# Column-tiled sums of squares of x, and a decode batch with copies of its own, in a two-layer hybrid decoder step

## The diff under test

The squares of x: feature block k goes with a 128x32 matrix of minus ones into the 32 PSUM partitions from 32 (k % 4), so that four blocks stand beside each other. ScalarE then copies the four partial sums to SBUF (step "part"), and one more matmul with the 128x128 minus ones adds them and spreads the sum (step "all_x"). The decode batch has copies of its keys, values and queries (own_k, own_v, q9), and its tiles lie in the banks Z[2] and Z[3]; unit 0 of the next pair no longer waits for it, unit 1 still waits for its last step, and the first keys' weigh step waits only for the third of the values that it reads. The constant matrix 1/256 of the layer norm is replaced by the minus ones with a scale afterwards, and the constants are fewer. The planner gets other costs, ranks by step, a term for VectorE and GpSimd holding their shared port, a term of 0.09 us where TensorE changes its tiling, and other orders of the projections and gates; so the order of steps changes on every engine.

```diff
-BLOCK_ORDER = [("sq", 0), ("sk", 0), ("sv", 0), ("ca", 0), ("cb", 0), ("rq", 0), ("rk", 0), ("rv", 0), ("ca", 1), ("cb", 1),
-               ("sq", 1), ("sk", 1), ("sv", 1), ("rg", 0), ("rq", 1), ("rk", 1), ("rv", 1), ("sg", 0),
-               ("sq", 2), ("sk", 2), ("sv", 2), ("rg", 1), ("rq", 2), ("rk", 2), ("rv", 2), ("sg", 1), ("cg", 0), ("cg", 1), ("rg", 2), ("sg", 2)]
+BLOCK_ORDER = [("sq", 0), ("sk", 0), ("sv", 0), ("ca", 0), ("cb", 0), ("ca", 1), ("rk", 0), ("cb", 1), ("rv", 0), ("rq", 0),
+               ("sq", 1), ("sv", 1), ("sk", 1), ("rg", 0), ("rq", 1), ("rv", 1), ("rk", 1), ("sg", 0), ("sq", 2), ("sk", 2),
+               ("sv", 2), ("rk", 2), ("rg", 1), ("rq", 2), ("sg", 1), ("rv", 2), ("cg", 0), ("cg", 1), ("rg", 2), ("sg", 2)]
...
+RANKS = {("ACT", "ln_mean"): -1.5, ("ACT", "ro"): 0.5, ("DVE", "log"): 2, ("PE", "ro"): -8, ("DVE", "sample_o"): 1, ("ACT",
+         "sample_k"): -2.5, ("ACT", "weigh"): -3, ("PE", "all_x"): -26, ("PE", "sample_k"): -7, ("DVE", "sample_l"): 2.5, ("ACT",
...
+TILED = {"score": (1, 1), "weigh": (0, 2), "ro": (0, 0), "sample_k": (0, 3), "sample_v": (3, 3), "sum_x": (3, 3)}
...
+                if e == "DVE" and self.shared(step):
+                    start = max(start, held["POOL"])
+                if e == "POOL":
+                    start = max(start, held["DVE"])
+                if e == "PE" and tiles_of(step)[0] != mode:
+                    start += 0.09
...
-        sb_v = part(QB + 1, P)
+        sb_v = part(QB, P)
...
+        own_v = sb("own_v", [P, 2, P])
+        own_k = wide[:, 0:2, :].rearrange("p a n -> p (a n)")[:, 512:512 + P]
...
-        z9 = Z[0][:, 0:6 * NS]
+        z9 = Z[3][:, 0:6 * NS]
         q9 = q9_pad[:].rearrange("p b h t -> p (b h t)")
         row_z = Z[2][:, :].rearrange("p (a n) -> p a n", a=2)
-        row_v = Z[3][:, 0:2 * P].rearrange("p (a n) -> p a n", a=2)
+        row_v = Z[3][:, 6 * NS:6 * NS + 2 * P].rearrange("p (a n) -> p a n", a=2)
+        joined9 = Z[2][:, 0:2 * NS]
...
-                    if u >= 2:
-                        pe.wait_ge(s_a.sem, s_a.at((p, u - 2, 1)))
-                    elif u == 1 and p > 0:
-                        pe.wait_ge(s_rowc.sem, s_rowc.at((p - 1, "v")))
+                    old = (p, u - 2) if u >= 2 else (p - 1, U - 2 + u)
+                    if old[0] >= 0:
+                        pe.wait_ge(s_a.sem, s_a.at((*old, 1)))
+                    if u == 1 and p > 0:
+                        pe.wait_ge(s_o.sem, s_o.at((p - 1, "sample")))
...
-                    if u == 0:
-                        pe.wait_ge(s_copy.sem, s_copy.at(("vtok", "sv", p, CH - 1)))
-                        if p > 0:
-                            pe.wait_ge(s_o.sem, s_o.at((p - 1, "sample")))
-                    else:
+                    if kb % 3 == 0:
+                        pe.wait_ge(s_copy.sem, s_copy.at(("vtok", "sv", p, kb // 3)))
+                    if u > 0:
                         pe.wait_ge(s_o.sem, s_o.at((p, u - 1)))
+                    elif p > 0:
+                        pe.wait_ge(s_o.sem, s_o.at((p - 1, U - 1)))
...
+                    pe.wait_ge(s_keepf.sem, s_keepf.at((p, U - 1)))
+                    pe.wait_ge(s_q9.sem, s_q9.at(p))
+                    pe.wait_ge(s_k9.sem, s_k9.at(p))
+                    nc.tensor.matmul(z9[:, 2 * w:3 * w], own_k, q9, start=True, stop=False, skip_group_check=True)
...
-                    pe.wait_ge(s_o.sem, s_o.at((p, U - 1)))
                     for half in range(2):
-                        last = nc.tensor.matmul(AV[:, NS * half:NS * half + NS], kept_v[:, half, :], own_row, start=(half == 0),
+                        last = nc.tensor.matmul(joined9[:, NS * half:NS * half + NS], kept_v[:, half, :], own_row, start=(half == 0),
...
-                    l, c, q = step[1:]
-                    if l == 0 and c == 0 and q == 0:
+                    l, c, h = step[1:]
+                    if l == 0 and c == 0 and h == 0:
                         pe.wait_ge(s_zero, 2)
-                    for k in (2 * q, 2 * q + 1):
+                    for k in range(4 * h, 4 * h + 4):
+                        r = slice(32 * (k % 4), 32 * (k % 4) + 32)
                         pe.wait_ge(s_sqa.sem, s_sqa.at(("x", l, c, k)))
-                        last = nc.tensor.matmul(SUM_X[c], negones, x_squares[k], start=(k == 0), stop=(k == KB - 1))
-                    last.then_inc(s_sqm.sem, s_sqm.mark((l, c, q)))
+                        last = nc.tensor.matmul(SUM_X[c][r, :], negones[:, 0:32], x_squares[k], start=(h == 0), stop=(h == 1),
+                                                skip_group_check=True)
+                    last.then_inc(s_sqm.sem, s_sqm.mark((l, c, h)))
+                elif kind == "all_x":
+                    l, c = step[1:]
+                    pe.wait_ge(s_part_x.sem, s_part_x.at((l, c)))
+                    nc.tensor.matmul(SUM_X[c], negones, rstd[:, 0, :], start=True, stop=True).then_inc(s_sumx.sem, s_sumx.mark((l, c)))
...
+                elif kind == "part":
+                    l, c = step[1:]
+                    act.wait_ge(s_sqm.sem, s_sqm.at((l, c, 1)))
+                    if c > 0:
+                        act.wait_ge(s_sumx.sem, s_sumx.at((l, c - 1)))
+                    nc.scalar.activation(rstd[:, 0, :], SUM_X[c], ACT.Copy).then_inc(s_part_x.sem, s_part_x.mark((l, c)))
...
+                elif kind == "k9":
+                    p = step[1]
+                    act.wait_ge(s_copy.sem, s_copy.at(job_of("sk", p, CH - 1)))
+                    if p > 0:
+                        act.wait_ge(s_rows.sem, s_rows.at((p - 1, "k")))
+                    nc.scalar.activation(own_k, sb_k[:, LAST:NT], ACT.Copy).then_inc(s_k9.sem, s_k9.mark(p))
...
+                elif kind == "q9":
+                    p = step[1]
+                    dve.wait_ge(s_q.sem, s_q.at(job_of("sq", p, CH - 1)))
+                    if p > 0:
+                        dve.wait_ge(s_rows.sem, s_rows.at((p - 1, "k")))
+                    for h in range(2):
+                        r = slice(64 * h, 64 * h + 64)
+                        last = nc.vector.tensor_copy(q9_pad[r, :, h, :], sb_q[r, SEQ:NT].rearrange("p (b t) -> p b t", b=DEC_BATCH))
+                    last.then_inc(s_q9.sem, s_q9.mark(p))
```

More of the change, by code:

```diff
@@ L208, in add @@
         assert node not in self.nodes, node
-        self.nodes[node] = (cost, [a for a in after if a is not None], lag)
-        self.rank[node] = rank
+        pairs = [a if len(a) == 2 and isinstance(a[1], float) else (a, 0.0) for a in after if a is not None]
+        self.nodes[node] = (cost, pairs, lag)
+        self.rank[node] = rank + RANKS.get((engine, step[0]), 0)
         self.land[node] = land if land is not None else {"PE": 0.25, "SP": 2.25}.get(engine, 0.05)
@@ L219, in order @@
         for n, (_, after, _) in self.nodes.items():
-            for a in after:
+            for a, _ in after:
                 if a in self.nodes:
@@ L228, in order @@
         out = {e: [] for e in ENGINES}
[L229 removed]
+        held = {"DVE": 0.0, "POOL": 0.0}
+        mode = 0
         job_of_bank, jobs = [None] * RING, 0
@@ L238, in order @@
                     for k in range(need):
-                        held = job_of_bank[(jobs + k) % RING]
-                        if held is not None and held not in end:
+                        other = job_of_bank[(jobs + k) % RING]
+                        if other is not None and other not in end:
                             t = None
                             break
-                        if held is not None:
-                            t = max(t, end[held] + 0.1)
+                        if other is not None:
+                            t = max(t, end[other] + 0.1)
                     if t is None:
@@ L258, in order @@
             free[e] = start + cost
+            if e == "PE":
+                mode = tiles_of(step)[1]
+            if e == "DVE" and self.shared(step) or e == "POOL" and step[0] in SHARED_BY_POOL:
+                held[e] = start + cost
             end[n] = start + cost + self.land[n]
@@ L270, in order, with shared @@
         return out
+    def shared(self, step):
+        return step[0] in SHARED_BY_DVE or step[0] == "proj" and LOAD[step[1]][0] == "out"
     def lag_of(self, n, end):
         cost, after, lag = self.nodes[n]
-        return max([end[a] for a in after], default=0.0) + lag
+        return max([end[a] + more for a, more in after], default=0.0) + lag
     def penalty(self, n, start):
@@ L356, in plan @@
                 g.add(e, ("lo", l, c, q), 1.0 if e == "DVE" else 1.9, ACTn("hi", l, c, q), rank=0 if c == 2 or not l else 1, lag=-0.3)
-            g.add("ACT", ("root_x", l, c), 1.15, PEn("sum_x", l, c, QUARTERS - 1), rank=0)
+            g.add("ACT", ("part", l, c), 0.45, PEn("sum_x", l, c, 1), PEn("all_x", l, c - 1) if c else None, rank=0)
+            g.add("PE", ("all_x", l, c), 0.65, ACTn("part", l, c), rank=20 if c and not l else 0)
```

(39 more changed lines are left out.)

122 lines of the change are left out of this document (71 added, 51 removed).

## The program it belongs to

```python
for l in range(DEPTH):                       # 2 layers; 1024 prompt rows + 8 x 4 decode rows
    h = rmsnorm(x, norm_pre)                 # sum of squares over D_MODEL = 1024
    p = h @ w_in                             # 1024 x 3840: retention, stick-breaking, conv, gates
    q, k = rope(rq), rope(rk) * HEAD_DIM ** -0.5
    o_r, S = retention(q, k, rv, S0);  o_r = head_groupnorm(o_r) * silu(rg)
    # stick-breaking, 6 heads of 64; the decode rows also see 256 paged past keys
    z = q @ k.T * scale + bias
    log_stop = where(kpos < qpos, log_sigmoid(-z), 0)
    after = reverse_cumsum(log_stop) - log_stop
    o_s = where(kpos < qpos, exp(log_sigmoid(z) + after), 0) @ v * silu(sg)
    o_c = (silu(layernorm(depthwise_conv(a * sigmoid(b)))) @ pw_w) * silu(cg)
    x = x + rmsnorm(concat([o_r, o_s, o_c]) @ w_out, norm_post)
```

## Where the time went without the edit

| | |
|---|---|
| median of 3 runs | 1452.54 us (1452.2 to 1453.28) |
| profiled execution, its time | 1451.64 us |
| profiled execution, its span | 1449.8 us |
| mean granted TensorE clock | 0.983 |
| busy in the span: TensorE (PE) | 1382.0 us (95%) |
| VectorE (DVE), ScalarE (ACT), GpSimd (POOL) | 891.5, 764.6, 530.4 us |

### Profiler output for the unedited kernel

One profiled execution on the slowest core, in us unless ns is written; L12 is line 12 of the kernel. 1 busy time (PEld: TensorE's weight loads), 2 busy tenths in 40 slices (PEclk: granted clock), 3 DMA queues, 4 the chain that ended last, 5 costly groups with the idle time before them and its releaser, 6 DMA issues.

```text
span 1449.8 us, 22660 instructions
## 1 busy us (share of the span) xinstructions
PE 1382.0 (95%) x8328; PEld 1176.3 (81%) x8328; DVE 891.5 (61%) x1378; ACT 764.6 (53%) x1517; POOL 530.4 (37%) x446
## 2 busy tenths in 40 slices
PE   6999899999999999999999999998999999999996
PEld 4888678778778878899978886886767888789995
DVE  2528998985542455476762398999745235545665
ACT  4555442476435555576645644336754364656642
POOL 1535531444423453131234454234343145431211
PEclk9999999999999999999999999999999999999998
DMA  6212004111023110535342110231111311015353
GB/s 230 73 60 74 20 19 128 59 51 38 15 78 109 54 35 16 164 133 186 120 144 74 44 49 16 63 99 64 36 34 45 98 65 54 16 59 194 130 172 109
DMA packets 81167, 116.99 MB, mean 81 GB/s; under 512 B 17442, under 2 KB 62882, under 8 KB 80930
## 3 DMA queue, kind: packets, MB, share of 16 engines
q1 hardware_dynamic: 65794, 59.98, 13.2%
q10 hardware_dynamic: 15264, 55.58, 11.5%
HBM read 89.81 MB, written 19.23 MB: 75 GB/s over the span
## 4 chain that ended last, share of the span: by engine, by line
PE 74%; DVE 16%; issue 4%; ACT 3%; POOL 1%; DMA 0%; SPq 0%; ACTq 0%; DVEq 0%
PE ring L1051 17%; PE ring L1053 16%; PE ring L1052 16%; DVE MX L1709 6%; PE AV L1202 3%; DVE MX L1710 3%; PE Z L1166 3%; PE Z L1266 2%; DVE MX L1806 2%; PE Z L1182 1%; DVE stop_lo L1584 1%; PE ring L1088 1%; PE ring L1074 1%; PE Z L1196 1%; PE Z L1180 1%
## 5 line engine op out<-in xcount | busy, mean ns | idle before, releaser
L1051 PE MATMUL ring<-H_hi,w_hi 128*128 128x352 f32 x1824 | 608.1, 333 | 13.4 <-DVE H_lo L899 5.4
L1053 PE MATMUL ring<-H_hi,w_lo 128*128 128x352 f32 x1824 | 587.6, 322 | 0.0
L1052 PE MATMUL ring<-H_lo,w_hi 128*128 128x352 f32 x1824 | 586.9, 322 | 0.0
L1051 PEld LDWEIGHTS ring<-H_hi,w_hi 128*128 128x128 f32 x1824 | 343.5, 188 | 49.4 <-issue 21.1
L1052 PEld LDWEIGHTS ring<-H_lo,w_hi 128*128 128x128 f32 x1824 | 344.4, 189 | 4.3
L1053 PEld LDWEIGHTS ring<-H_hi,w_lo 128*128 128x128 f32 x1824 | 343.6, 188 | 0.0
L908 POOL TENSOR_TENSOR w_lo<-w_raw,w_hi 128x1024 fp32r<-128x1024 f32 x58 | 149.5, 2577 | 306.4 <-ACT w_hi L1292 306.4
L1890 POOL TENSOR_SCALAR attend<-attend 128x512 f32<-128x512 f32 (+4 forms) x144 | 180.4, 1271 | 112.8 <-ACT attend L1361 112.8
L1577 DVE SCALAR_TENSOR_TENSOR attend<-Z,vec_sb,attend 128x512 f32<-128x512 f32 (+4 forms) x144 | 84.8, 613 | 138.4 <-ACT attend L1369 137.4
L1709 DVE SCALAR_TENSOR_TENSOR MX<-MX,vec_sb 128x1023 f32<-128x1023 f32 (+14 forms) x120 | 165.6, 1380 | 2.2
L1292 ACT ACTIVATE w_hi<-w_raw 128x1024 fp32r<-128x1024 f32 x82 | 86.6, 1056 | 69.2 <-PE ring L1053 43.6
(11 more groups left out here) (164 smaller groups left out, 1901.5 us busy)
## 6 DMA issues: line engine op xcount, KB each, us to landing
w_raw<-in_w ACTq DMA_DIRECT2D x81, 512.0 KB, 3.5
state<-in_w ACTq DMA_DIRECT2D x25, 512.0 KB, 3.5
out_yT<-MX SPq DMA_DIRECT2D x12, 704.0 KB, 4.3
swapped<-raw_rot SPq DMA_DIRECT2D x144, 44.0 KB, 1.9
attend<-in_cache_k SPq DMA_DIRECT2D x96, 64.0 KB, 1.9
attend<-in_cache_v SPq DMA_DIRECT2D x96, 64.0 KB, 2.2
attend<-in_xT SPq DMA_DIRECT2D x3, 1408.0 KB, 12.4
attend<-out_yT SPq DMA_DIRECT2D x3, 1408.0 KB, 12.6
```

Source lines behind the costliest of these rows:

```text
L1051: nc.tensor.matmul(in_ring(step), a, x, start=(n_k == 0), stop=False)
L1052: nc.tensor.matmul(in_ring(step), a, y, start=False, stop=False)
L1053: last = nc.tensor.matmul(in_ring(step), b, x, start=False, stop=(n_k == KB - 1))
```

## On the chip

New time over old: 0.9774, so faster.

The changed kernel takes 1419.9 us (median of 4 runs, 1417.64 to 1421.69) against 1452.39 us for the kernel before on the same chip: a ratio of 0.9774, 95% interval 0.9757 to 0.9791, or 32.5 us less.

A forecast was written before the change was run, and what follows sets the result against it. The prediction took TensorE to bound the kernel, busy 1382.0 of 1449.8 us. From 1452.5 us it took 18 us for shorter sums of squares and 9 us for the order, giving about 1425 us, range 1407 to 1439.

The forecast's parts named there:

- shorter sums of squares: Tiled sums of squares: TensorE busy time falls by about 24 us, of which 18 us are counted as gained.
- TensorE bounds the kernel, so its freed time counts almost whole: TensorE, busy 1382.0 of 1449.8 us in one queue: time removed counts almost whole, except in the first 22 us.
- The order gives 9 us: TensorE's idle time outside start and end: freer decode batch and better-informed planner take away 9 us, the least certain term.
- The decode batch beside the next pair takes away waits: Decode batch running beside the next pair should, with the planner, remove some TensorE idle time; both together counted 9 us.
- Copy and spreading matmul lengthen the chain by about 1 us: First chunk of layer 0 and each layer's start: copy and second matmul lengthen the chain by about 1 us.
- Poor order as the way to the other side: Stop-matmul waits double and layers' first projections wait longer: adds 25 us, about 1460 us; slower by over 0.2% at 0.04.

## Looking back

### Why the time was forecast well and the reasons were not

The forecast was 1425 us, in a range of 1407 to 1439; 1419.9 was measured. Its sum was 18 us from shorter sums of squares and 9 us from the order. The total came close by luck: two wrong terms made up for each other.

**Main cause.** Most of the gain comes from two small edits that change the order of the steps on every engine. The weigh step of stick-breaking waits only for the third of the token-ordered values that it reads. The planner's assumed TensorE times for the score and weigh steps are lower (a constant of 0.3 us a score step falls to 0.14 or 0.01, one of 0.2 us a weigh step to 0.02). Those two alone, in the kernel before with full-width sums, its other planner numbers and its serial decode batch, took 1424.3 us against 1452.8: 28.5 of the 32.5 us. On top of tiled sums (1453.9 us) each was run alone: the cost numbers, which change nothing but the order, gave 1440.9 us (13.0 less) and the thirds 1437.9 us (16.0 less). With tiled sums and the decode copies added, in the same order of TensorE's steps, the kernel took 1426.4 us, and 1420.6 with the old decode waits put back, so these parts give nothing clear of the noise there. The rest of the new planner then gives 6.5 us (1426.4 to 1419.9).

The wait of the stop matmul, which makes the running sums of stick-breaking, for the low halves of its input was 20.3 us before, 11.4 us with the two edits alone and 5.8 us in the changed kernel. Why the new order meets fewer waits isn't shown. It is not that its times are truer: in the kernel before a score step took 0.94 us of TensorE and a weigh step 1.49 us in the mean, where the old numbers assume 0.95 and 1.41 us and the new ones 0.74 and 1.22. That another change of the order, made for no reason, would gain as much isn't ruled out either; none was run.

**TensorE bounds the kernel, so its freed time counts almost whole: failed.** The forecast took 24 us of busy time off the sums and counted 18 of it as gained. Four blocks of squares fell from 2.54 to 0.80 us, and the lines of the sums kept TensorE busy for 20.7 us instead of 35.9, 15.2 less. Part of the difference is that the forecast began from 38.3 us, a sum of records that lie partly over each other. What failed is that the freed time counts almost whole. Put alone into the kernel before, with TensorE's other steps in the same order, tiled sums gave 1453.9 us, ratio 1.0008 with an interval of 0.9993 to 1.0023: nothing. TensorE's idle time rose by 8.5 us, 7.9 us of it in the first 40 us and from 680 to 760 us, where the queue then stands earlier at squares or partial sums that aren't there yet, and busy time fell by only 6.3 us. The forecast took the squares to bind TensorE in the first chunk of the first layer alone; but of the 7.3 us of idle time that it put there, 2.66 us lie ahead of the last chunk of the second layer. In the changed kernel's order, undoing the tiling cost 10.1 us (1430.0 us). So the term was sized at 18 us and measured 0 to 10, by the order around it. A share of 95% busy is no proof that freed time is gained: much of it was freed at the very places where TensorE is bound by others.

**The order gives 9 us: mis-sized.** It was the smaller and less certain term, and is the larger: 22 us or more, since undoing the tiling in the changed kernel cost only 10.1 us. The forecast looked at the decode batch, the planner's port and tiling terms; taking out those terms with the ranks, the new input times and the new orders of projections and gates cost only 6.5 us (1426.4 us). It passed over the edits that look like details, a wait split in three and two constants, which make 28.5 us by themselves.

**The decode batch beside the next pair takes away waits: failed.** With the new work under the old planner the kernel took 1426.4 us (ratio 0.9827, interval 0.9811 to 0.9843), and with the old waits put back in nearly the same order 1420.6 us (0.9809, 0.9777 to 0.9841): the free decode batch gained nothing. Under the new planner, serial decode planned again cost 46.8 us (1466.7 us); part of that is a mean granted clock of 0.962 against 0.981. The ranks were made for the other dependencies, and old work under the new planner was slower than the kernel before too (1472.2 us). What the freedom is worth under ranks made for each case stays open; no run here has that.

**Copy and spreading matmul lengthen the chain by about 1 us: right in kind.** With tiled sums in the kernel before, TensorE waited 2.7 us for the copied sums, and the first projection began at 22.55 us instead of 22.06. In the changed kernel that wait was 1.1 us, and another order outweighed it: the first projection began at 19.43 us (20.09 in that order with full-width sums), because ScalarE squares its first four blocks ahead of converting weights, in the timeline from 4.00 us on without the pause of 4.65 us for a weight transfer:

```profile
4.00 0.88 ACT L1390 ACTIVATE raw_rot<-MX 128x352 f32<-128x352 f32 x2 [1.99 <-DMA MX<-in_xT]
4.86 0.88 ACT L1390 ACTIVATE swapped<-MX 128x352 f32<-128x352 f32 x2
```

In the kernel before, the second pair of blocks waits behind that conversion:

```profile
4.00 0.88 ACT L1321 ACTIVATE raw_rot<-MX 128x352 f32<-128x352 f32 x2 [1.98 <-DMA MX<-in_xT]
9.53 1.06 ACT L1292 ACTIVATE w_hi<-w_raw 128x1024 fp32r<-128x1024 f32 x1 [4.65 <-DMA w_raw<-in_w]
10.49 0.87 ACT L1321 ACTIVATE swapped<-MX 128x352 f32<-128x352 f32 x2
```

**Poor order as the way to the other side.** The forecast's rival was that the waits of the stop matmul double and the kernel ends at about 1460 us. They did not double. But the danger was real in size: the same planner with other dependencies ended at 1466.7 and 1472.2 us, not by these waits (4.3 and 4.0 us there).

### What to carry to other kernels

Where a planner fixes in-order queues, treat its cost numbers and the grain of its waits as part of the kernel: 0.16 to 0.29 us less on two kinds of step, 72 of each, was worth 13 us, and waiting for the third that is read instead of the whole, with the order that follows from it, was worth 16 us. Don't take the numbers of the fastest plan for measured times: here they were further from the trace than the old ones, so they are knobs to be tried on the chip. Ask of every saved microsecond of the busiest engine whether the engine is the one waited for at that place; where it waits for others, the saving becomes idle time. Test a change and its new schedule apart, since the schedule can hide, make or undo the gain.

### What the hardware showed unexpectedly

Equal instructions cost different TensorE time with the order: 1359.9 us busy in the changed kernel, 1385.4 us with serial decode planned again, with mean granted clocks of 0.981 and 0.962. In the stretch from 370 to 420 us of the latter the mean clock was 0.83 between the levels of 1.2 and 2.4 GHz, with 50.00 - 45.55 = 4.45 us idle. From 575 to 590 us it idled for 2.24 us in short waits, and from 590 to 600 us it was busy throughout at a granted clock of 0.50, the level of 1.2 GHz. Read so, a wait of the queue was paid a second time as slower matmuls. The Trainium skill, "TensorE: Matmul & The Clock Gate", HAM oscillation, tells of a kernel in which waits between short bursts of matmuls let the clock fall back; the trace agrees in that these stretches at 1.2 GHz come with or just behind such waits. The share of the clock that wasn't granted, times the span, is (1 - 0.962) x 1464.5 against (1 - 0.981) x 1419.2, or 28.7 us more, beside 25.5 us more busy time.
